# RMSNorm by token halves, sums of squares in one block, and a two-pass sort in a two-layer decoder trunk

### Which function is being tuned?

```python
h = rms_norm(x, g_norm1[l]) * (1.0 + scale1[:, None]) + shift1[:, None]
u = h @ w_in[l]                      # convolution, attention, gates
...
x = x + gate1[:, None] * merged
h2 = rms_norm(x, g_norm2[l]) * (1.0 + scale2[:, None]) + shift2[:, None]
x = x + gate2[:, None] * hierarchical_moe(h2, ...)   # 4 groups, 32 experts, top 2
```

### Which lines change?

Reciprocal, product with `x`, gain and shift run for tokens 0 to 127 and then for 128 to 255, over all chunks; the input blocks that are tiled by tokens, and the logits, wait for the half that they read. The sums of squares stand in one block behind the products of the stage ahead. Behind the second norm's sums come the two condition items (layer 0) or 18 warming products (layer 1). The sum of the next layer's modulation moves behind the transposes of `hT`, eight warming products become eleven, and the sort takes all rounded parts and then all rests; VectorE makes the last two rests behind the first one-hots.

```diff
         y_turned, y_kept, y_out = sem("y_turned"), sem("y_kept"), sem("y_out")
 
         EACH_LAYER = dict(
-            sq_ready=2 * 4, ssq_ready=2, std_ready=2, scaled=2 * 2, gain_ready=2, h_ready=DC, h_late_ready=DC, index_rotated=1, q_rms_ready=1,
+            sq_ready=2 * 4, ssq_ready=2, std_ready=2 * TC, scaled=2 * TC, gain_ready=2, h_ready=DC * TC, h_late_ready=DC * TC, index_rotated=1, q_rms_ready=1,
             q_std_ready=1, q_rotated=1, turn_done=4, turn_kept=4, index_done=2, index_kept=2, index_read=1,
             att_done=3, att_masked=3, att_max=3, att_exp=2 * HEADS, prob_turned=6, prob_kept=6, pv_done=2,
             attn_ready=2, attn_turned=1, attn_kept=1, conv_ready=1, mean_ready=1, centred=1, ln_sq_ready=1,
...
                     pe.wait_ge(item_in[l][i % NITEM], 16 * (i // NITEM + 1))
                     return item_slot(l, i)[:, 0:n].rearrange("p (c n) -> p c n", c=c)
 
-                def wait_h(n, c):
+                def wait_h(n, t, c):
 
                     ready, nth = (s.h_ready, c) if c < DC // 2 else (s.h_late_ready, c - DC // 2)
-                    pe.wait_ge(*ready.at(DC // 2 * (n - 1) + nth + 1))
+                    pe.wait_ge(*ready.at(DC // 2 * (TC * (n - 1) + t) + nth + 1))
 
                 def run_block():
 
...
                         wt = item(DC, DC * n)
                         for t in range(TC):
                             for c in range(DC):
-                                if t == 0:
-                                    wait_h(1, c)
+                                wait_h(1, t, c)
                                 last = mm(ps[:, bank + t, 0:n], hT[:, c, t * P:(t + 1) * P], wt[:, c, :],
                                           start=c == 0, stop=c == DC - 1)
                     else:
...
                         last.then_inc(s.item_used.sem, 1)
                     elif n % 2:
                         last.then_inc(s.out_done.sem, 1)
-                    if n in (3, 5, 7):
-                        sum_squares(s, 2, (n - 3) // 2)
-
-
+
+
+                for p in range(4):
+                    sum_squares(s, 2, p)
                 if l + 1 < DEPTH:
                     whole_ada_item(PE_ADA[4])
-                    sum_squares(s, 2, 3)
                     whole_ada_item(PE_ADA[5])
-                    sum_modulation(5, partial_next, l + 1, 0)
                 else:
-                    keep_warm(10)
-                    sum_squares(s, 2, 3)
-                    keep_warm(8)
+                    keep_warm(18)
                 pe.wait_ge(route_in[l], 16 * N_ROUTE)
-                for c in range(DC):
-                    wait_h(2, c)
-                    for t in range(TC):
+                for t in range(TC):
+                    for c in range(DC):
+                        wait_h(2, t, c)
                         last = mm_halves(ps[:, 4 + 2 * t, 0:GROUPS + NE], hT[:, c, t * P:(t + 1) * P],
                                   w_route[:, l, c, :], start=c == 0, stop=c == DC - 1)
                 last.then_inc(s.logits_done.sem, 1)
...
                         last = turn(ps[:, g, i * P:(i + 1) * P], hT[:, 4 * half + i, t * P:(t + 1) * P])
                     last.then_inc(s.hn_turned.sem, 1)
 
+                if l + 1 < DEPTH:
+                    sum_modulation(7, partial_next, l + 1, 0)
                 hint = pe.mark_branch_hint_location()
                 pe.wait_ge(const_rest_in, 16)
                 pe.wait_ge(*s.member_ready.at(1))
...
                 mm_halves(ps[:, 5, 2 * NE:3 * NE], ones, member[:, 0, :], start=True, stop=False)
                 mm_halves(ps[:, 5, 2 * NE:3 * NE], ones, member[:, 1, :], start=False, stop=True).then_inc(
                     s.rank_done.sem, 1)
-                keep_warm(8)
+                keep_warm(11)
 
                 def sort(half):
 
                     slots = slice(half * T, (half + 1) * T)
-                    pe.wait_ge(*s.hn_rest_ready.at(4))
+                    pe.wait_ge(*s.hn_kept.at(4))
                     pe.wait_ge(*s.onehot_ready.at(TC * (half + 1)))
                     if half == 1:
                         pe.wait_ge(*s.sorted_kept.at(4))
-                    for c in range(DC):
-                        for part in (hn_rounded, hn_rest):
+                    for part in (hn_rounded, hn_rest):
+                        if part is hn_rest:
+                            pe.wait_ge(*s.hn_rest_ready.at(4))
+                        for c in range(DC):
                             for t in range(TC):
                                 last = mm(ps[:, 4 + c // 2, (c % 2) * T:(c % 2 + 1) * T], part[:, t, c, :],
-                                          sorter[:, t, slots], start=part is hn_rounded and t == 0,
-                                          stop=part is hn_rest and t == TC - 1)
-                        if c % 2:
-                            last.then_inc(s.sorted_done.sem, 1)
+                                          sorter[:, t, slots], start=part is hn_rounded and t == 0 and c % 2 == 0,
+                                          stop=part is hn_rest and t == TC - 1 and c % 2 == 1)
+                            if part is hn_rest and c % 2:
+                                last.then_inc(s.sorted_done.sem, 1)
 
                 def turn_spread():
 
...
                                       stop=j == 3 and part is made_rest)
                     if c % 2:
                         last.then_inc(s.final_done.sem, 1)
-                    if l + 1 < DEPTH and c in (3, 5, 7):
-                        sum_squares(sig[l + 1], 1, (c - 3) // 2)
                 if l + 1 < DEPTH:
-                    sum_squares(sig[l + 1], 1, 3)
+                    for p in range(4):
+                        sum_squares(sig[l + 1], 1, p)
 
 
             for g in range(4):
...
                         act.wait_ge(*s.x_ready.at(4 * (n - 1) + p + 1))
                         activate(square[:, 2 * p:2 * p + 2, :], xT[:, 2 * p:2 * p + 2, :],
                                  ACT.Square).then_inc(s.sq_ready.sem, 1)
-                    if l == 0 and n == 2:
-                        keep_ada(4)
                     act.wait_ge(*s.ssq_ready.at(n))
-                    activate(std[:, :], ps[:, 7, 0:T], ACT.Sqrt, bias=eps, scale=1.0 / D).then_inc(s.std_ready.sem, 1)
+                    for t in range(TC):
+                        part = slice(t * P, (t + 1) * P)
+                        activate(std[:, part], ps[:, 7, part], ACT.Sqrt, bias=eps,
+                                 scale=1.0 / D).then_inc(s.std_ready.sem, 1)
                     if l == 0:
-                        for nth in range(4) if n == 1 else (5,):
+                        for nth in range(4) if n == 1 else (4, 5):
                             keep_ada(nth)
                     act.wait_ge(*s.gain_ready.at(n))
-                    for c in range(DC // 2):
-                        if c % 2 == 0:
-                            act.wait_ge(*s.scaled.at(2 * (n - 1) + c // 2 + 1))
-                        activate(hT[:, c, :], hT[:, c, :], ACT.Identity, bias=modulation(l, shift)[:, c:c + 1],
-                                 scale=gain[:, l, n - 1, c:c + 1]).then_inc(s.h_ready.sem, 1)
+                    for t in range(TC):
+                        act.wait_ge(*s.scaled.at(TC * (n - 1) + t + 1))
+                        part = slice(t * P, (t + 1) * P)
+                        for c in range(DC // 2):
+                            activate(hT[:, c, part], hT[:, c, part], ACT.Identity, bias=modulation(l, shift)[:, c:c + 1],
+                                     scale=gain[:, l, n - 1, c:c + 1]).then_inc(s.h_ready.sem, 1)
 
                 act.wait_ge(const_in, 16)
                 norm(1, SHIFT1)
...
                     stt(out=acc, in0=wt[:, DC - 1, :], scalar=silu_c[:, DC - 1, 0:1], in1=acc,
                         op0=ALU.mult, op1=ALU.add).then_inc(s.ada_used.sem, 1)
 
-                def keep_modulation(ml, third, bank, nth):
+                def keep_modulation(ml, third, bank, nth, column=0):
 
                     dve.wait_ge(*s.mod_summed.at(nth))
                     a, b = 16 * third, 16 * third + 16
-                    do(tt(mod[:, ml, a:b], ps[:, bank, 0:16], row(ml, "b_ada")[:, a:b], ALU.add))
+                    do(tt(mod[:, ml, a:b], ps[:, bank, column:column + 16], row(ml, "b_ada")[:, a:b], ALU.add))
 
                 def gains(n, scale, g):
                     return stt(out=gain[:, l, n, :], in0=modulation(l, scale), scalar=1.0, in1=row(l, g),
                                op0=ALU.add, op1=ALU.mult)
 
-                def norm():
-
-                    do(v.reciprocal(rstd[:, :], std[:, :]))
-                    for p in range(4):
-                        ins = tt(hT[:, 2 * p:2 * p + 2, :], xT[:, 2 * p:2 * p + 2, :],
-                                 rstd[:, :].unsqueeze(1).to_broadcast([P, 2, T]), ALU.mult)
-                        if p < 2:
-                            ins.then_inc(s.scaled.sem, 1)
-                        else:
```

(49 more changed lines are left out.)

### What does the profiler show before the change?

How to read it: one execution, slowest core, us unless ns; L and a number is a source line. 1 busy time by engine, 2 the same in 40 slices (tenths; PEclk the granted TensorE clock), 3 DMA queues, 4 the chain that set the end, 5 groups by cost and what they waited for, 6 DMA issues and landing times.

```text
span 1005.5 us, 14521 instructions
## 1 busy us (share of the span) xinstructions
PE 912.9 (91%) x5936; PEld 621.5 (62%) x5936; DVE 471.0 (47%) x1049; ACT 225.9 (22%) x433; POOL 9.9 (1%) x21
## 2 busy tenths in 40 slices
PE   4899999999689999988889999999978999998886
PEld 3457788877465555544474787887876555554445
DVE  0378799793641111111149779989264111111113
ACT  2102331301322222211241214321032222211123
POOL 1000100000000000000000001000000000000000
PEclk9999999998899999999999999999989999999999
DMA  9999522678959999999993953342964999999971
GB/s 276 398 408 404 184 84 84 214 270 353 376 187 381 422 426 423 423 426 422 417 352 130 349 192 120 139 161 91 376 253 164 378 422 424 425 422 426 424 303 43
DMA packets 85831, 305.89 MB, mean 304 GB/s; under 512 B 4240, under 2 KB 6912, under 8 KB 69376
## 3 DMA queue, kind: packets, MB, share of 16 engines
q1 hardware_dynamic: 85344, 304.44, 76.1%
q0 software_dynamic: 416, 0.46, 0.6%
HBM read 303.84 MB, written 1.05 MB: 303 GB/s over the span
## 4 chain that ended last, share of the span: by engine, by line
PE 64%; DVE 12%; DMA 10%; SPq 8%; ACT 3%; issue 2%; DVEq 0%; ACTq 0%
PE ps L542 16%; PE ps L807 15%; PE ps L822 8%; DMA space<-in_w_up 7%; PE ps L487 5%; PE ps L733 4%; DVE space L1239 4%; SPq L456 3%; PE ps L707 3%; SPq L458 3%; PE ps L536 3%; SPq L462 2%; DMA space<-in_w_ada 2%; PE ps L787 2%; PE ps L607 2%
## 5 line engine op out<-in xcount | busy, mean ns | idle before, releaser
L807 PE MATMUL ps<-space,hT 128*64 128x256 f32 x2048 | 235.0, 382 | 22.5 <-DMA space<-in_w_up 18.5
L807 PEld LDWEIGHTS ps<-space,hT 128*64 128x64 f32 x2048 | 142.5, 137 | 99.2 <-DMA space<-in_w_up 23.5
L542 PE MATMUL ps<-hT,space 128*128 128x256 f32 x768 | 170.9, 384 | 0.2 <-DMA space<-in_w_in 0.2
L542 PEld LDWEIGHTS ps<-hT,space 128*128 128x128 f32 x768 | 146.7, 192 | 24.2 <-issue 4.1
L487 PEld LDWEIGHTS ps<-const,space 128*128 128x128 f32 (+1 forms) x564 | 62.9, 146 | 101.7 <-issue 87.0
L822 PE MATMUL ps<-space,rstd 128*64 128x512 f32 x512 | 124.0, 605 | 0.0
L1616 DVE COPY space<-ps 128x256 f32<-128x256 f32 x64 | 27.2, 424 | 202.1 <-PE ps L807 202.1
L487 PE MATMUL ps<-const,space 128*128 128x128 f32 (+1 forms) x564 | 97.3, 295 | 23.0 <-DMA space<-in_conv_w 9.8
L1106 ACT COPY space<-ps 128x512 f32 x64 | 37.7, 589 | 290.1 <-PE ps L487 290.1
L1381 DVE SCALAR_TENSOR_TENSOR space<-space,taps 128x256 f32<-128x256 f32 x232 | 92.3, 480 | 0.0
L1239 DVE SCALAR_TENSOR_TENSOR space<-space,silu_c 128x512 f32<-128x512 f32 x108 | 81.2, 752 | 3.8
(11 more groups left out here) (178 smaller groups left out, 762.2 us busy)
## 6 DMA issues: line engine op xcount, KB each, us to landing
space<-in_w_gate SPq DMA_DIRECT2D x64, 1024.0 KB, 16.8
space<-in_w_up SPq DMA_DIRECT2D x64, 1024.0 KB, 18.8
space<-in_w_down SPq DMA_DIRECT2D x64, 1024.0 KB, 16.3
space<-in_w_ada SPq DMA_DIRECT2D x24, 2048.0 KB, 14.4
space<-in_w_in SPq DMA_DIRECT2D x14, 2048.0 KB, 18.3
space<-in_w_out SPq DMA_DIRECT2D x4, 2048.0 KB, 7.7
space<-in_w_attn_out SPq DMA_DIRECT2D x2, 2048.0 KB, 8.5
space<-in_w_conv_out SPq DMA_DIRECT2D x2, 2048.0 KB, 8.1
```

Of the source, the lines that this page charges most:

```text
L542: last = mm(ps[:, bank + n // 2, (n % 2) * T:(n % 2 + 1) * T], wt[:, c, n * P:(n + 1) * P], hT[:, c, :], start=c == 0, stop=c == DC - 1)
L807: last = mm(ps[g * BLK:(g + 1) * BLK, 0, 0:FE], xe[:, buffer, c, :], gate_up_of(slot)[:, g, c, :], start=c == 0, stop=c == DC - 1)
```

### How fast was the old version?

| what | value |
|---|---|
| median of 3 runs (lowest, highest) | 1006.91 us (1000.61, 1007.96) |
| the profiled execution, its own time | 1007.3 us |
| its span | 1005.5 us |
| granted TensorE clock, mean | 0.983 |
| busy share: TensorE, VectorE, ScalarE | 91%, 47%, 22% |
| HBM read over the span | 303 GB/s |
| chain that ended last: PE, DVE, DMA | 64%, 12%, 10% |

### Faster or slower?

Run time went down by 0.81%.

The change makes the kernel faster: 996.52 us median of 19 runs (994.34 to 1001.08) against 1006.25 us for the kernel before (19 runs, 999.15 to 1009.17), a ratio of 0.9919 with a 95% interval of 0.9902 to 0.9935. By the ratio that is 8.2 us; the medians differ by 9.7 us. The two differ because the kernel before scatters unevenly: 16 of its 19 runs took 1004.01 us or more, and three took 999.15 to 1000.61.

What follows compares the result with a forecast made beforehand. The prediction took TensorE to bound layer 1's mixer and expert weights to stream from the first experts' use, so savings reach the end. Boundary 4.5, layer 1 3.0 and layer 0 1.2 sum to 8.7 us: 998 us, range 991 to 1004.

Steps and rivals of the forecast that it cites:

- The three terms: Savings at the layer boundary (4.5 us), in layer 1's second norm (3.0 us) and in layer 0's second norm (1.2 us).
- Layer 0: Layer 0's second norm: about 2.0 us of sums and waiting go, warming products and bunched copies take 0.8 back; net 1.2.
- The boundary: Between the layers: 1.8 us of sums saved, first input product about 2.5 us after the reciprocal, not 5.1; together 4.5 us.
- Layer 1's second norm: Sums save 1.8 us, the last pair's wait 1.3; one-hots come 1.27 us earlier, bunched copies cost 0.4; net 3.0 us.
- The halves and the two-pass sort: Halves: boundary input starts after about 2.5 us, nothing for logits; layer 1's one-hots 1.27 us earlier, bunched copies cost 0.4.
- The way to a slower kernel: Clock drops in the first two input blocks and sort runs slowly: about 10 us lost, 1012 us; over 1% slower, chance 0.06.
- The other half of that warning: The sort too runs slowly, as it did in layer 0 before; part of the same 1012 us case.
- The wait behind the branch: Before layer 0's sort: TensorE starts only after 3.36 us in which nothing visible holds it, so earlier one-hots bring nothing.

### Why was the prediction right in its sum and not in its terms?

The forecast was 998 us, and the kernel took 996.52, 0.9919 of before with an interval of 0.9902 to 0.9935. The direction and the range held. The three terms did not, and they erred in opposite ways, so the closeness of the sum is luck.

**The main cause.** The gain comes from moving the sums of squares behind the products, above all in layer 0's second norm. With the sums in blocks alone the kernel took 996.04 us (0.9900 of before, 0.9860 to 0.9939); with the block in layer 0's second norm alone 997.87 us (0.9929); with nothing but that norm's first sum moved two output blocks later 1000.89 us (0.9947, 0.9917 to 0.9978). In the kernel before TensorE waited 1.77 us at that sum, since the update of x whose square it sums was queued on VectorE behind a condition item. The page "Trainium Architecture — The Big Picture" of the Trainium skill says in "What this means for kernel authors" that a matmul on TensorE doesn't block a copy on VectorE unless a semaphore is put between them. The trace agrees, here in the other direction: the semaphore wait of one small sum tied TensorE to VectorE's backlog for 1.77 us.

**Layer 0 was foreseen at 1.2 us net.** This was the step that failed most. The forecast counted about 2 us of sums and waiting and took back 0.8 for warming products and bunched copies. It left no room for the 1.77 us wait beside 1.9 us for two sums, nor for the clock behind the wait; the block of sums in this norm alone brought 7.1 us. The execution before ran the 32 products behind the wait in 9.22 us and the next 32 in 7.07; the granted clock fell from 1.00 to windows of 0.69 and 0.77. Of four profiled kernels with the wait, three show this (9.22, 10.11 and 9.96 us for the 32 products) and one does not (7.17); of four without it none does, nor does layer 1 in any of the eight, where the wait is absent. The page "TensorE: Matmul & The Clock Gate" of the Trainium skill says in Part 1 that the array's default is the throttled state and that activity releases it. The trace agrees as far as the order goes, full activity, a gap, then 1.2 GHz for a few microseconds. That the gap causes the fall is made likely by these counts and by 5.3 us gained where the gap itself is 1.8, and it is not proved: in the profiled execution with the one sum moved, the wait behind the branch was shorter too (0.45 us after the one-hots for 3.36), which is a rival for a part of the 5.3. The mean granted clock over all runs rose from 0.9751 to 0.9779 with that sum moved, by an estimate at most 2.8 us of full speed, so the clock can carry most of the difference.

In the profiled execution of the whole change layer 0 came out at 1.4 us (4.14 us ahead at its last expert product, 2.75 ahead before its output products), near the 1.2 of the forecast, again by luck. 7.3 us were won up to the root and 5.9 lost behind it, and the forecast had neither at anything like that size: the halves in series, the low clock (0.50 through the transposes), the modulation's sum now on the path (3.58 us), three more warming products, and a first expert at the low clock (5.36 us for 3.67). With the sums alone 9.4 us were left there (10.03 - 0.66).

**The boundary was foreseen at 4.5 us.** Against the last expert product of layer 0, the first input product came 3.1 us earlier in the profiled execution after (7.27 - 4.14). The mechanism was right, both terms were mis-sized. Moving two pairs of sums takes 1.8 us from ahead of the last product, but the block then runs 3.6 us behind it and gives part of it back; with the sums alone the boundary gained 1.1 us (11.17 - 10.03). The halves were to bring the first input product from 5.14 us after the start of the reciprocal to 2.5 us and brought it to 3.42. About 0.6 us of the miss are the 18 warming products: the first shifted chunk was there at 523.65, and the product began at 524.28, behind them. They were issued to hold the clock, and here they were the last thing to be waited for.

**Layer 1's second norm was foreseen at 3.0 us.** Its listed terms (1.8 + 1.3 + 1.27 - 0.4) make 4.0; the step to 3.0 was left without a price, perhaps for the three more warming products. The root came 2.2 us earlier, as moved sums make it (8.99 us ahead at the output products, 11.22 at the root). Then it was spent: from root to logits took 8.6 us for 7.4, since two halves in series on VectorE cost more than one pass whose chunks ScalarE and TensorE could already take up, where the forecast had said that the split gains nothing but also that it costs nothing; the warming products at the low clock, 5.06 us for 22 instructions, held the sort back to 1.2 us after the one-hots (0.15 before); and the first expert's products ran at the low clock, 5.36 us for 3.67. At the last expert product 0.45 us of this norm were left (9.44 - 8.99), less than two single executions scatter by.

**The halves and the two-pass sort** had carried a good part of the forecast, some 2.7 us of the boundary and 0.9 of layer 1. Alone, the halves measured 1.0012 of before (0.9985 to 1.0039) and the sort 0.9997 (0.9966 to 1.0027). In the profiled execution with the halves alone they win 1.7 us at the boundary and lose 2.2 us in layer 0, where root to logits took 9.15 us for 6.94, and 1.7 us in layer 1 (9.09 for 7.38). The one-hots that were to come 1.27 us earlier bring nothing where TensorE is late itself: with the two-pass sort alone layer 0's sort began 1.81 us after them. The modulation's sum in its new place with three more warming products was slower alone, 1.0027 (1.0001 to 1.0053).

**The way to a slower kernel**, the clock in the first two input blocks after reordered idle stretches, did not come: they ran at full clock (1.00), and the reordering removed the longest gap among the output products instead. The other half of that warning did come: layer 0's routing and sort ran at the low clock in the profiled execution after (0.50 in the transposes, 0.59 in the sort), and of the 10.07 us that it was ahead at the root 5.63 were left at the sort.

**The wait behind the branch** was rightly taken as a thing that earlier one-hots don't shorten: from the one-hots to the sort it was 3.36 us before and 4.45 after (3.94 of them behind the last warming product). It varies, however: 3.03 us in the profiled execution with the modulation's sum moved, 1.81 with the two-pass sort alone, 0.65 with the halves alone, 0.45 with one sum moved, and 0.15, no wait at all, with the sums alone and with layer 0's block alone. The page "Runtime: NRT & Kernel Launch" of the Trainium skill says in "Instruction fetch mechanics" that a taken branch whose target is not at hand forces a fetch by DMA before the engine goes on. The traces name no engine as releaser of the wait, which fits a wait for instructions and does not show one; what decides its length was not tried and stays open.

### What carries over to other kernels?

Before a small product that depends on another engine is put between large independent ones, look at what stands ahead of its producer in that engine's queue: TensorE pays for the whole backlog, and its products behind the gap may run at the lower clock too. Gather such products behind the independent work, or move each one far enough back that its operand is surely there. Splitting a chain in halves pays only where the consumer can start on the first half; where it needs both, the second half comes later than the whole did. Warming products ahead of a wait should end before the wait does, and be sized for the clock at which they run.

### What did the runs show of the hardware?

- A gap of 1.77 us in TensorE activity that was full but for gaps of 0.95 us and less was followed, in three of four profiled executions, by several microseconds at 1.2 GHz (windows of 0.69 and 0.77), and in one by none. Without it, the same products ran at full clock in all twelve cases at hand (layer 0 of four executions, layer 1 of eight).
- With that gap the kernel scatters widely: 29 runs of the kernel before lay between 997.52 and 1011.58 us, 12 runs with layer 0's sums in a block between 995.61 and 1001.23, 12 with only the first sum moved between 995.52 and 1003.11. In 52 runs of the kernel before, the time went with the mean granted clock: 0.981 to 0.986 in the seven under 1001 us, 0.968 to 0.981 in the others. A single run can be off this line: the profiled execution before had 0.983 and took 1007.3 us.
- The wait between one-hots and sort behind a branch, with no engine as its releaser, was 0.15 to 4.45 us in eight profiled kernels that differ little there.
- Half the columns is not half the time: a reciprocal of 256 columns took 1.75 us and one of 128 took 0.95; ScalarE's four shifts took 2.08 us at 256 columns and 1.65 at 128.
